# Expert weights in half-size transfers, a ring of eight result tiles, one row transfer a tile

### What is the reference?

```
gate = ...                       # two of 16 experts a token, both from one group of four
out = zeros_like(h)              # h: (512, 1024)
for e in range(16):              # w1, w3: (1024, 512); w2: (512, 1024), 2 MB each
    he = silu(h @ w1[e]) * (h @ w3[e])
    out = out + gate[:, e:e + 1] * (he @ w2[e])
```

### What was edited?

A weight matrix, 16 KB on each of 128 partitions, is loaded by two transfers of 8 KB a partition instead of one; the counts that TensorE waits for follow. `RING` goes from 4 to 8 result tiles. The rows of a tile are fetched by one transfer over all 128 partitions, and its results sent by one, where each pair of tiles had four transfers of 32 partitions; the last pair, which ScalarE sends, keeps its four. The ring moves onto memory that the scattered rows were read from, so VectorE first waits for that scatter.

```diff
-RING = 2 * BATCH
+RING = 4 * BATCH
+RUN = 2048
+LANDED = 3 * 16 * (8 * 512 // RUN)
...
-        ysb = alloc(RING * DQ)
-        beats = ysb[:, 0:TL * NG * EPG * 2 * EPG].rearrange("p (g e f) -> p g e f", e=EPG, f=2 * EPG)
+        ysb = yo.rearrange("p t d -> p (t d)")[:, AHEAD * BATCH * DQ:(AHEAD * BATCH + RING) * DQ]
+        beats = alloc(2 * TL * NG, EPG, 2 * EPG)[:, 0:TL * NG]
...
-                    sp.dma_start(wmem[p][i], src.rearrange("(p k) n -> p (k n)", p=P)).then_inc(S_("w_in%d" % p), 16)
+                    for at in range(0, 8 * 512, RUN):
+                        sp.dma_start(wmem[p][i][:, at:at + RUN], src.rearrange("(p k) n -> p (k n)", p=P)[:, at:at + RUN])\
+                            .then_inc(S_("w_in%d" % p), 16)
...
             def out_rows(done, before=None):
 
                 if before is not None:
-                    dve.wait_ge(S_("y_sent"), ((before + BATCH - 1) // BATCH) * (16 * NQ))
+                    dve.wait_ge(S_("y_sent"), ((before + BATCH - 1) // BATCH) * (16 * BATCH))
...
+            for i in range(2):
+                dve.wait_ge(S_("x_sent%d" % i), 16 * TL)
+            dve.wait_ge(S_("x_picked"), PICKED)
             for j in range(1, RING + 1):
                 tile(j)
...
-            part = lambda ring, b, n: ring[:, bass.ds((b & (n - 1)) * (BATCH * DQ), BATCH * DQ)]
-            rows = lambda b: slots[bass.ds(b * (BATCH * R), BATCH * R), :]
+            tile_of = lambda ring, b, n, i: ring[:, bass.ds((b & (n - 1)) * (BATCH * DQ) + i * DQ, DQ)]
+            rows = lambda b, i: slots[bass.ds(b * (BATCH * R) + i * R, R), :].rearrange("r (q c) -> q r c", c=DQ)
 
             def load_x(b):
-                for q in range(NQ):
-                    pool.dma_start(part(xrow, b, AHEAD)[q * R:(q + 1) * R, :].rearrange("r (i c) -> r i c", c=DQ),
-                                   rows(b)[:, q * DQ:(q + 1) * DQ].rearrange("(i r) c -> r i c", i=BATCH)).then_inc(S_("xrow_in"), 16)
+                for i in range(BATCH):
+                    pool.dma_start(tile_of(xrow, b, AHEAD, i), rows(b, i)).then_inc(S_("xrow_in"), 16)
 
             def send_y(b):
-                for q in range(NQ):
-                    pool.dma_start(rows(b)[:, q * DQ:(q + 1) * DQ].rearrange("(i r) c -> r i c", i=BATCH),
-                                   part(ysb, b, 2)[q * R:(q + 1) * R, :].rearrange("r (i c) -> r i c", c=DQ)).then_inc(S_("y_sent"), 16)
+                for i in range(BATCH):
+                    pool.dma_start(rows(b, i), tile_of(ysb, b, RING // BATCH, i)).then_inc(S_("y_sent"), 16)
```

More of the change, by code:

```diff
@@ L1319, in _ @@
             hi = bound(1, 2)
-            pe.wait_ge(S_("w_in0"), 48)
+            pe.wait_ge(S_("w_in0"), LANDED)
             up(0, 0)
@@ L1329, in _ @@
                     p = (i + 1) % NW
-                    lo = expert(trio * NW + i + 1, lo, p, i, trio * 48 + (96 if p == 0 else 48))
+                    lo = expert(trio * NW + i + 1, lo, p, i, trio * LANDED + (2 * LANDED if p == 0 else LANDED))
             n = bound(NE, 2 * NE)
@@ L1828, in x_row @@
                 act.wait_ge(S_("x_turned"), PICKED - 1 + j)
-                act.wait_ge(S_("xrow_in"), ((j + 1) // BATCH) * (16 * NQ))
+                act.wait_ge(S_("xrow_in"), ((j + 1) // BATCH) * (16 * BATCH))
                 run(xq, xrow[:, bass.ds(((PICKED - 1 + j) & (AHEAD * BATCH - 1)) * DQ, DQ)], ACT.Copy).then_inc(S_("xq_ready"), 1)
@@ L1853, in _ @@
                 act.dma_start(dst.rearrange("(i r) c -> r i c", i=BATCH),
-                              ysb[q * ROWS_A_TILE:(q + 1) * ROWS_A_TILE, bass.ds((last & 1) * (BATCH * DQ), BATCH * DQ)]
+                              ysb[q * ROWS_A_TILE:(q + 1) * ROWS_A_TILE, bass.ds((last & (RING // BATCH - 1)) * (BATCH * DQ), BATCH * DQ)]
                               .rearrange("r (i c) -> r i c", c=DQ)).then_inc(S_("y_last"), 16)
@@ L3001, in _ @@
                 if b > first:
-                    pool.wait_ge(S_("xrow_in"), 16 * NQ * (b - first))
+                    pool.wait_ge(S_("xrow_in"), 16 * BATCH * (b - first))
                 load_x(b)
@@ L3009, in pair_of_tiles @@
                 pool.wait_ge(S_("xq_ready"), b * BATCH + BATCH)
-                pool.wait_ge(S_("xrow_in"), (b + AHEAD - first) * (16 * NQ))
+                pool.wait_ge(S_("xrow_in"), (b + AHEAD - first) * (16 * BATCH))
                 load_x(b + AHEAD)
@@ L3013, in pair_of_tiles @@
                 if not isinstance(b, int):
-                    pool.wait_ge(S_("y_sent"), b * (16 * NQ))
+                    pool.wait_ge(S_("y_sent"), b * (16 * BATCH))
                 send_y(b)
@@ L3020, in _ @@
                 pair_of_tiles(b)
-            pool.wait_ge(S_("y_sent"), ((rest + RING - 1) // BATCH) * (16 * NQ))
+            pool.wait_ge(S_("y_sent"), ((rest + RING - 1) // BATCH) * (16 * BATCH))
             def fetch_y(i):
@@ L3030, in _ @@
             pool.sem_inc(S_("pool_passed"), 1)
-            pool.wait_ge(S_("xrow_in"), nb * (16 * NQ) + 16 * NQ * (AHEAD - first - 1))
+            pool.wait_ge(S_("xrow_in"), nb * (16 * BATCH) + 16 * BATCH * (AHEAD - first - 1))
             pool.sem_inc(S_("pool_passed"), 1)
```

### Where does the old version spend its time?

One profiled execution on the slowest core, in us unless ns is written; L12 is line 12 of the kernel. 1 busy time (PEld: TensorE's weight loads), 2 busy tenths in 40 slices (PEclk: granted clock), 3 DMA queues, 4 the chain that ended last, 5 costly groups with the idle time before them and its releaser, 6 DMA issues.

```text
span 1624.7 us, 25817 instructions
## 1 busy us (share of the span) xinstructions
PE 1509.2 (93%) x9948; PEld 1054.1 (65%) x9949; DVE 922.5 (57%) x1587; ACT 388.8 (24%) x695; POOL 340.8 (21%) x377
## 2 busy tenths in 40 slices
PE   5999999999999999999999999999999988899872
PEld 2567567567566788878755558888775655665551
DVE  2557848758758889762277766564253243343335
ACT  4442432432432410001133325101111221111102
POOL 0206516417417400000000000000000033333332
PEclk9999999999999999999999999999999989999986
DMA  9803401411411467231101002132545279999994
GB/s 340 326 24 69 130 20 34 130 26 29 128 52 34 149 240 254 76 93 61 56 1 52 19 34 104 53 122 104 197 166 231 113 292 355 365 349 382 389 347 171
DMA packets 78814, 248.39 MB, mean 153 GB/s; under 512 B 9009, under 2 KB 18486, under 8 KB 72594
## 3 DMA queue, kind: packets, MB, share of 16 engines
q1 hardware_dynamic: 51984, 180.60, 30.5%
q0 software_dynamic: 15216, 48.71, 8.4%
q10 hardware_dynamic: 11538, 18.03, 4.1%
HBM read 225.67 MB, written 21.64 MB: 152 GB/s over the span
## 4 chain that ended last, share of the span: by engine, by line
PE 67%; DMA 13%; DVE 12%; issue 4%; ACT 2%; POOL 1%; ACTq 1%; POOLq 0%; DVEq 0%
PE psum L591 25%; PE psum L523 8%; DMA slots<-arena 6%; DMA arena<-exp_w_d 3%; PE psum L527 3%; PE psum L537 3%; DMA arena<-slots 3%; PE psum L704 2%; PE psum L1099 2%; PE psum L981 2%; PE psum L1279 2%; PE psum L863 1%; PE psum L838 1%; DVE arena L2395 1%; DVE arena L2173 1%
## 5 line engine op out<-in xcount | busy, mean ns | idle before, releaser
L591 PE MATMUL psum<-arena 128*128 128x256 f32 x2128 | 474.1, 380 | 6.9 <-DVE arena L2063 3.6
L591 PEld LDWEIGHTS psum<-arena 128*128 128x128 f32 x2128 | 400.9, 190 | 76.0 <-issue 20.0
L1279 PE MATMUL psum<-arena 128*32 128x256 f32 x2816 | 169.3, 392 | 19.6 <-DMA arena<-exp_w_d 13.7
L1279 PEld LDWEIGHTS psum<-arena 128*32 128x32 f32 x2816 | 106.8, 112 | 77.3 <-issue 36.5
L523 PE MATMUL psum<-arena 128*128 128x512 f32 x320 | 140.5, 592 | 0.0
L523 PEld LDWEIGHTS psum<-arena 128*128 128x128 f32 x320 | 59.2, 189 | 69.6 <-issue 69.3
L1991 DVE SCALAR_TENSOR_TENSOR arena<-arena 128x772 f32<-128x772 f32 (+1 forms) x96 | 101.9, 1062 | 3.4
L1292 PE MATMUL psum<-arena 128*32 128x256 f32 x1408 | 86.4, 384 | 14.8 <-DVE arena L2810 14.4
L2967 POOL IOTA arena<- 128x4 int32 x1 | 0.1, 132 | 449.6 <-DVEq L486 449.6
L2932 POOL TENSOR_TENSOR arena<-arena 128x512 f32<-128x512 f32 x64 | 89.2, 1401 | 17.9 <-ACT arena L1598 17.7
L2916 POOL TENSOR_TENSOR arena<-arena 128x512 f32<-128x512 f32 x32 | 45.1, 1410 | 214.9 <-ACT arena L1536 214.9
(11 more groups left out here) (418 smaller groups left out, 2199.7 us busy)
## 6 DMA issues: line engine op xcount, KB each, us to landing
arena<-exp_w_d SPq DMA_DIRECT2D x48, 2048.0 KB, 18.2
arena<-w_in_d SPq DMA_DIRECT2D x22, 2048.0 KB, 7.9
arena<-ada_w_d POOLq DMA_DIRECT2D x8, 2048.0 KB, 8.7
slots<-arena POOLq DMA_DIRECT2D x1, 9216.0 KB, 27.4
arena<-ada_w_d SPq DMA_DIRECT2D x4, 2048.0 KB, 20.2
arena<-decay_rows ACTq DMA_DIRECT2D x16, 512.0 KB, 6.8
arena<-ssd_proj_d SPq DMA_DIRECT2D x4, 2048.0 KB, 7.9
arena<-slots POOLq DMA_DIRECT2D x92, 64.0 KB, 7.4
```

The costliest lines, as they stand in the source:

```text
L591: ins = mmul(bank((name, at))[:, i * 256:(i + 1) * 256], held[:, k, i * P:(i + 1) * P], passed[:, k, :], start=(p in (1, 5, 6) and i == 0 ...
L1279: ins = mmul(psU[q * R:(q + 1) * R, 0:2 * HF].rearrange("r (w n) -> r w n", w=2), XT[:, k, :], by_q[:, :, k, q, :], start=(k == 0), stop=( ...
```

### What were the times without the change?

| | |
|---|---|
| median of 3 executions | 1632.47 us (1624.72 to 1632.64) |
| the profiled execution | 1626.33 us, span 1624.7 us |
| busy share of the span: PE, DVE, ACT, POOL | 93%, 57%, 24%, 21% |
| ScalarE waiting for fetched rows, 1170 to 1625 us | 93.1 us, 21 times |
| TensorE waiting for weights, 1300 to 1600 us | 13.7 us, 3 times |
| weight transfers, 1290 to 1625 us | 42 of 2048 KB, median 18.8 us to landing |

### What did the forecast say?

The prediction took the stream of weights to bound the expert loop: 1632.5 us less 7.1 us of idle stream and 1.1 us of issues for the last pair gave about 1624 us, with a range of 1611 to 1634 us.

### What happened to the run time?

Slower: a run takes 1.4% more time than it did.

The changed kernel takes 1651.43 us as the median (1647.97 to 1655.96), the kernel before, measured beside it, 1629.15 us (1624.72 to 1632.64). The ratio is 1.0136, 95% interval 1.0112 to 1.0159: slower by 22 us, or 1.4%. The profiled execution of the changed kernel took 1655.96 us, its span is 1653.6 us. Its first matmul by w1 and w3 starts 2.7 us earlier than before (1310.3 against 1313.0 us) and its last one 27.7 us later (1618.0 against 1590.3 us), so the time goes in the loop and a little behind it.

What follows compares the result with a forecast made beforehand.

Steps and rivals of the forecast that it cites:

- two transfers a pair of tiles instead of four as a relief: Row fetches and result sends in the expert loop: fewer transfers each way would help cut the waits of the small transfers.
- the landing of rows: Row transfers of 64 KB in the expert loop: their median landing of 7.4 us would fall by about half.
- the idle time that four stretches of the stream had shown: Weight stream, four stretches of 10 us: 7.1 us idle because TensorE gave weight buffers back late, all to be won.
- two issues fewer for the last pair: End of the loop: two issues of 0.54 us fall away for the last pair, about 1.1 us won.
- a stream that loses rate through half-size weight transfers: Expert loop: 5% of 389 GB/s lost over 250 us costs 12.5 us, ending about 1637 us; slower by over 0.5%: 0.08.
- the stream of weights for the bound of the loop: Expert loop: DMA engines fully taken at 389 GB/s from 1480 to 1500 us, TensorE not; weight bytes stay the same.
- VectorE's wait for the ring: VectorE before writing results: the 48.3 us wait would nearly vanish, but most of it is not on the deciding path.
- VectorE's new wait for the scattered rows: VectorE's added wait for the scattered rows: should cost nothing, since TensorE holds VectorE there anyway.

### Why was the prediction wrong, and where it was right?

The prediction was 1624 us; the measured time was 1651.43 us, on the other side of the kernel before (1629.15 us).

**The main cause.** Fetching and sending a tile of 32 rows by one transfer over 128 partitions puts its data, by the packet counts, on 4 of the 16 DMA engines, where each of the four transfers a pair of tiles used all 16. With that cut alone put back to four transfers a pair (the old cut), the changed kernel took 1622.9 us: 28.6 us less, more than the whole loss of 22 us. Cut so that the data sit on 2 engines, at the old number and size of transfers, it took 1701.4 us; cut into eight transfers a pair that use all 16 engines, 1624.3 us. The trace counts it: 96 packets of 16 bytes a transfer with 4 engines, 112 with 2, none with 16, that is 8 on every engine without data. Rows and results then land late, a fetch in 9.9 us instead of 6.0 beside the same half-size weights, a send in 10.4 instead of 5.7. TensorE waits 23.9 us instead of 3.6 for VectorE, whose work late rows hold up, and the stream of weights, which shares the engines, runs slower: 330 GB/s instead of 378 from 1340 to 1540 us, with the 8 KB weight packets at 375.7 ns instead of 347.9. Both are read from one execution each, and how much of the 28.6 us either is worth alone is not shown.

**The step that failed.** The prediction counted two transfers a pair of tiles instead of four as a relief: it took a transfer over 128 partitions for the same thing as one over 32, only larger, expected the landing of rows to fall by about half, and had no term in its sum for what the new cut costs. The landing rose from 7.4 to 9.9 us, and the cut cost 28.6 us. The diff had the sign of it: the DRAM pattern went from rows outermost (32) to column blocks outermost (4). The rule on the number of engines stands in the Trainium skill ("DMA: Bandwidth & Descriptors", section "Why a DMA increments its semaphore by 16 and not by 1").

Two smaller terms failed with it. The sum took off 7.1 us, the idle time that four stretches of the stream had shown; in the loop of the changed kernel no packet covers 10.6 us, against 10.8 before. And 1.1 us were to come from two issues fewer for the last pair, but ScalarE sends the last pair by four transfers in both kernels, so nothing could fall away there; from the last weight packet to the end of the span the profiled executions took 43.8 us before and 46.9 after.

**The rival that was named was the wrong one.** For a slower kernel the prediction named a stream that loses rate through half-size weight transfers, 1637 us. The stream did lose rate, but not for that reason: with the half-size weight transfers alone, and rows and ring as before, the kernel took 1622.3 us against 1629.9, and the sum of its weight packets rose by 1.1 us of 223.

**What was right, and what was luck.** The prediction took the stream of weights for the bound of the loop, with its idle time as all that could be won. The DMA engines, on which weights are most of the load, were indeed taken 99% of the time before the change, from 1340 to 1540 us:

```profile
1340.00:1540.00 200.00, 179.22 (x3144) 117.46 (x3140) 74.97 (x197) 22.17 (x65) 72.22 (x134) 0.97 0.99 369
```

That the 7.1 us of idle time lie so close to the 7.6 us that half-size weight transfers alone gained is in part luck: the idle time of the loop fell by 5.5 us there (10.8 to 5.3), the weight packets gave 1.1 us back, and the two profiled executions compared differ by 3.1 us, less than the medians.

Also right, in the main: most of VectorE's wait for the ring, 48.3 us, was not worth its time. With half-size weight transfers alone, and still a ring of four, it fell to 7.1 us and the kernel gained 7.6 us. Some of it did reach TensorE, which waited 14.4 us for those results before and 2.5 us with half-size weights alone:

```profile
PE psum L1292 <- DVE arena L2810: 14.4, 10, 4.6
```

The ring of eight itself brought nothing beside half-size weights and the old cut of the rows (1622.9 us, against 1622.3 with the ring of four), but little of the wait was left for it to remove; with whole weights and the old cut it was not tried. In both kernels GpSimd sends a pair of tiles only when the pair before has landed, so a larger ring lets results wait, not leave sooner. VectorE's new wait for the scattered rows is in the kernel of 1622.9 us too, so it cost nothing that shows, as forecast.

**What stays open.** Why an 8 KB weight packet takes 28 ns longer beside one row transfer a tile than beside the old cut: the 16-byte packets between the weights, or four engines with all the row data while the others have none. No run separates the two. The number of 16-byte packets alone does not set it: in the loop with the data on 2 engines there are 16,529 of them, against 8,018 in the changed kernel's, and a weight packet takes 361.6 ns, less than 375.7, though there the stream also stood more. The trace does not say which engine a packet ran on; the number of engines is inferred from the counts. Nor did a run keep the column blocks outermost in DRAM with the data on 16 engines; the row packets themselves took only 2.6 us more. That the fetches cost two to three times what the sends cost (7.8 to 9.3 us with the sends alone one a tile) fits TensorE waiting for fetched rows, but the two were not tried the other way round.

### What carries over to other kernels?

Before merging several DMA transfers into one, look at the outermost dimension of both sides. Here the merge took that of the DRAM side from 32 to 4, and with it the data from 16 engines to 4 by the packet counts: for a pair of tiles each way, eight transfers of 32 KB on 16 engines were 27 us better than two of 128 KB on 4. A count of very small packets that rises while the number of transfers falls is the sign to look for. Where short transfers share the engines with a bulk stream, halving the bulk pieces was worth 7.6 us here, and a deeper ring nothing on top of it. And a longer wait for a resource need not be the loss: TensorE waited 31.4 us for weights in the slow kernel and 29.3 us in the one that was 28.6 us faster.

### What was not expected of the hardware?

- A transfer issued by GpSimd whose data, by the packet counts, sit on fewer than 16 engines comes with packets of 16 bytes, which fit 8 on each of the other engines, as many as the 4 KB packets on each engine in use (8,448 in the changed kernel, 19,712 with data on 2 engines). By themselves they took 6.2 us per engine in the loop of the changed kernel.
- Fewer, larger transfers were the worse ones where they lost engines: 1651.4 us with two of 128 KB a pair of tiles, 1622.9 with four of 64 KB, 1624.3 with eight of 32 KB. The Trainium skill, "DMA: Bandwidth & Descriptors", section "Rules for kernel authors", advises to coalesce many small transfers into one large one and calls those under 64 KB mostly overhead; here the measurement differs, since the merge cost engines.
- A weight packet of 8 KB took 309 ns in the median ahead of the expert loop, where no rows were in flight, one of 16 KB 611 ns: there halving them costs about 1% of the stream's rate, and beside the rows it let a fetch land in 6.2 us instead of 7.4.
